# Gate matrix of a PEER layer: the key-1 one-hot compared and weighted in one-token vector operations instead of a vector comparison and a GpSimd product

**Trace summary.** One profiled execution on the slowest core, in us unless ns is written; L12 is line 12 of the kernel. 1 busy time (PEld: TensorE's weight loads), 2 busy tenths in 40 slices (PEclk: granted clock), 3 DMA queues, 4 the chain that ended last, 5 costly groups with the idle time before them and its releaser, 6 DMA issues.

```text
span 3209.7 us, 30807 instructions
## 1 busy us (share of the span) xinstructions
PE 2824.2 (88%) x8284; PEld 1422.4 (44%) x8284; DVE 2270.4 (71%) x4247; ACT 454.4 (14%) x767; POOL 1596.6 (50%) x1248
## 2 busy tenths in 40 slices
PE   5998999999876166649999999999999999999996
PEld 3444565654433155524444444444444444444442
DVE  4202222218999699927888888888888887988878
ACT  1102454540000022210000001000010000010000
POOL 0000222322544566626766666666656666766663
PEclk9999999999988588879999999999999999999998
DMA  4111000000000024599999999999999999999995
GB/s 175 54 38 72 26 13 13 26 7 33 27 20 1 0 85 125 157 311 381 408 408 409 402 402 390 408 402 405 390 398 408 408 402 395 396 399 408 402 406 217
DMA packets 281808, 788.61 MB, mean 246 GB/s; under 512 B 22672, under 2 KB 88976, under 8 KB 281744
## 3 DMA queue, kind: packets, MB, share of 16 engines
q0 software_dynamic: 148608, 541.13, 42.8%
q1 hardware_dynamic: 93568, 141.56, 12.4%
q10 hardware_dynamic: 39568, 105.27, 8.6%
HBM read 741.74 MB, written 46.14 MB: 245 GB/s over the span
## 4 chain that ended last, share of the span: by engine, by line
PE 69%; issue 14%; DVE 6%; POOL 5%; DMA 2%; ACT 2%; DVEq 0%; ACTq 0%; POOLq 0%; SPq 0%
PE bank L967 27%; PE bank L956 26%; PE bank L769 5%; DVE arena L1199 4%; POOL arena L492 3%; PE bank L855 3%; PE bank L817 2%; PE bank L794 2%; POOL arena L496 1%; DMA arena<-in_peer_u,idx_u 1%; PE bank L834 1%; PE bank L824 1%; DMA gates_scratch<-arena 1%; PE bank L827 1%; ACT arena L600 1%
## 5 line engine op out<-in xcount | busy, mean ns | idle before, releaser
L956 PE MATMUL bank<-arena 128*128 128x512 f32 x2048 | 903.9, 594 | 39.9 <-DMA arena<-in_u_tiles 39.9
L967 PE MATMUL bank<-arena 128*128 128x512 f32 x2048 | 901.7, 593 | 6.6 <-DVE arena L1249 6.6
L527 POOL DMA_INDIRECT arena<-in_peer_u,idx_u x512 | 568.5, 1110 | 499.7 <-DVE arena L1232 345.9
L1232 DVE SCALAR_TENSOR_TENSOR arena<-arena 128x1024 f32<-128x1024 f32 x512 | 624.5, 1224 | 167.7 <-DMA arena<-in_peer_u,idx_u 146.4
L1240 DVE SCALAR_TENSOR_TENSOR arena<-arena,act_g 128x1024 f32 (+1 forms) x512 | 659.7, 1289 | 8.9 <-DVE act_g L1224 8.0
L532 POOL DMA_INDIRECT arena<-in_peer_v,idx_v x512 | 571.1, 1115 | 164.9 <-issue 140.7
L956 PEld LDWEIGHTS bank<-arena 128*128 128x128 f32 x2048 | 390.5, 191 | 532.7 <-issue 491.4
L967 PEld LDWEIGHTS bank<-arena 128*128 128x128 f32 x2048 | 390.0, 190 | 498.3 <-issue 490.4
L724 ACT ACTIVATE arena<-bank 128x512 f32<-128x512 f32 x128 | 76.4, 597 | 1533.4 <-PE bank L956 1532.9
L1255 DVE TENSOR_TENSOR arena<-arena,bank 128x512 f32<-128x512 f32 x256 | 170.6, 680 | 127.7 <-PE bank L967 127.7
L1199 DVE TENSOR_TENSOR arena<-iota_k,arena 128x1024 f32<-128x1024 f32 x128 | 252.5, 2049 | 3.5 <-ACT arena L677 3.5
(11 more groups left out here) (133 smaller groups left out, 2134.7 us busy)
## 6 DMA issues: line engine op xcount, KB each, us to landing
arena<-in_u_tiles ACTq DMA_DIRECT2D x128, 512.0 KB, 6.8
arena<-in_peer_v SPq DMA_DIRECT2D x32, 2048.0 KB, 15.5
gates_scratch<-arena SPq DMA_DIRECT2D x8, 4096.0 KB, 22.9
arena<-gates_scratch ACTq DMA_DIRECT2D x128, 256.0 KB, 8.3
arena<-in_wq_chunks SPq DMA_DIRECT2D x16, 512.0 KB, 3.3
arena<-in_peer_u,idx_u POOLq DMA_INDIRECT x512, 9.3
arena<-in_peer_v,idx_v POOLq DMA_INDIRECT x512, 9.7
arena<-in_x SPq DMA_DIRECT2D x8, 512.0 KB, 4.0
```

Source lines behind the costliest of these rows:

```text
L527: pool.indirect_dma_start(u_ring[:, k % U_RING, :], None, peer_u, bass.IndirectOffsetOnAxis(ap=idx_u[:, u_par, k:k + 1], axis=0)).then_inc ...
L956: mm = pe.matmul(bank[:, q % 2, :], ut_ring[:, q % 2, c, :], hT[:, c, DT:SEQ], start=(c == 0), stop=(c == DCH - 1))
L967: mm = pe.matmul(bank[:, 2 + o % OUT_RING, :], act_ring[:, s, cols(o // 2)], vt_ring[:, s, cols(o % 2, HALF)], start=(q == 0), stop=(q == ...
L1232: dve.scalar_tensor_tensor(row, row, 1.0, of_block(x1_all, b), ALU.mult, ALU.mult, accum_out=hid[:, par, k:k + 1]).then_inc(u_free, 1)
```

**Timings so far.**

| | us |
|---|---|
| median of 3 runs | 3212.9 (3209.34 to 3212.95) |
| the profiled execution, its own time | 3211.36 |
| its span in the trace | 3209.7 |
| DVE busy in the span | 2270.4 (71%) |
| PE busy | 2824.2 (88%) |
| POOL busy | 1596.6 (50%) |
| from the first comparison at L1199 to the end of the last product at L506 | 254.27 |

**Reference program.**

```python
q = (xt @ w_query).reshape(T, PEER_HEADS, 2, PEER_HALF_DIM)
scores = jnp.einsum('thpc,pnc->thpn', q, sub_keys)
top_s, top_i = lax.top_k(scores, PEER_TOPK)          # per half of the key
...
best_s, best_pos = lax.top_k(cand_s, PEER_TOPK)      # of 256 sums
expert_idx = jnp.take_along_axis(cand_i, best_pos, axis=-1)   # key1 * 128 + key2
gate = jax.nn.softmax(best_s, axis=-1)
...
hid = jnp.einsum('td,thkd->thk', xb, u_table[idx])
act = jax.nn.gelu(hid, approximate=False) * g
out = jnp.einsum('thk,thkd->td', act, v_table[idx])
```

**Modification.** The key-2 one-hot stays a comparison of 1024 elements. The key-1 one-hot of a batch is made by eight `tensor_scalar` operations, one a token, of 128 elements each: `iota_k` compared with the token's key-1 number and the result multiplied by the token's gate, both read as one scalar per partition from `pick_rows`. The last of the eight raises `key1_gated`. GpSimd's loop of this stage goes, and so does `key1_ready`. The 64 batches on DVE are written out instead of run in a hardware loop, and in a batch key 2 now comes first.

```diff
-        key1_ready = sem("key1_hot_ready")
...
-            def gate_batch(t, par):
-                pool.wait_ge(key1_ready, t + 1)
-                pool.tensor_tensor(key1_hot[:, par], key1_hot[:, par], per_token(2, t),
-                                   ALU.mult).then_inc(key1_gated, 1)
-
-            with pool.Fori(0, BATCHES // HOT_RING) as i:
-                for slot in range(HOT_RING):
-                    gate_batch(HOT_RING * i + slot, slot)
...
-            def hot_batch(t, par):
-                for r, hot, ready in ((0, key1_hot, key1_ready), (1, key2_hot, key2_ready)):
-                    dve.tensor_tensor(hot[:, par], iota_k[:].unsqueeze(1).unsqueeze(1).broadcast_to([P, BATCH // 4, 4, N_KEYS]),
-                                      per_token(r, t), ALU.is_equal).then_inc(ready, 1)
-
-            for slot in range(HOT_RING):
-                hot_batch(slot, slot)
-            with dve.Fori(1, BATCHES // HOT_RING) as i:
-                for slot in range(HOT_RING):
-                    dve.wait_ge(gates_done, HOT_RING * (i - 1) + slot + 1)
-                    hot_batch(HOT_RING * i + slot, slot)
+            def hot_batch(t, slot):
+                dve.tensor_tensor(key2_hot[:, slot], iota_k[:].unsqueeze(1).unsqueeze(1).broadcast_to([P, BATCH // 4, 4, N_KEYS]),
+                                  per_token(1, t), ALU.is_equal).then_inc(key2_ready, 1)
+                for k in range(BATCH):
+                    m = dve.tensor_scalar(key1_hot[:, slot, k // 4, k % 4, :], iota_k[:], pick_rows[:, 0, t * BATCH + k:t * BATCH + k + 1],
+                                          pick_rows[:, 2, t * BATCH + k:t * BATCH + k + 1], ALU.is_equal, ALU.mult)
+                m.then_inc(key1_gated, 1)
+
+            for t in range(BATCHES):
+                need(dve, gates_done, t - HOT_RING + 1)
+                hot_batch(t, t % HOT_RING)
```

**Forecast.** DVE, taking turns with GpSimd, was taken to bound the gate stage at 254.27 us; 1.14 + 8 x 0.266 = 3.27 us a batch, times 64, gives 209.1, 45 us sooner: 3168 us, range 3130 to 3206.

**After the run.** Change in run time: -1.6%.

The changed kernel takes 3161.1 us (median of 4 runs, 3159.7 to 3162.2) against 3212.9 (4 runs, 3209.3 to 3213.7): ratio 0.984, interval 0.983 to 0.986, so 51.8 us faster. The forecast was 3168, 45 us faster. The span of the profiled execution is 3158.1 us, 51.6 less than before.

A forecast was written before the change was run, and what follows sets the result against it.

The forecast's parts named there:

- What bounds the stage: Gate stage before: DVE sets the pace at 3.97 us a batch, its second comparison taking turns with GpSimd's 2.71 us product.
- The key-2 comparison, 1.14 us: DVE, once a batch: 1.222 us alone less 0.084 overlap, so 1.14 us.
- The short operation, 0.266 us: One-token key-1 operation on DVE: 227 + 123 = 350 ns in the record, less 84 overlap, 266 from start to start.
- What comes behind keeps its length: After the last gated batch: TensorE's last batch 2.62 us, ScalarE's copies and the last stores stay as long as before.
- What was costed at nothing: Gate stage: TensorE (2.44 us a batch), ScalarE (1.09), stores and reload, and the written-out loop were taken to add nothing.
- The loop written out: DVE's 576 operations in a row: taken as free, with up to 14 us for two code stalls left in the range.
- Stores and reload: Stage end: a 52.2 us block exceeds 30.5 + 12.9 = 43.4 us, so last stores don't meet the x1 reload.
- rival 2: Short operations on DVE: scalar reads hide wholly (TensorE bounds, 156 us stage, 3119 total) or half (3137); chance 13%.
- to wait for DVE ahead of most batches: Expected sign in the profile after: PE waiting for DVE ahead of most batches of the gate stage.
- rival 1: Short operations lose the fast form, one element a cycle: 331 ns, 3.79 us a batch, 3201 us total; chance 14%.
- rival 4: Short operations lose fast form and overlap: 416 ns, 4.55 us a batch, 37 us slower, 3250 total; chance 6%.
- rival 3: Short operations keep the fast form without overlap: 350 ns, 4.02 us a batch, 3 us slower, no difference; chance 7%.

The follow-up runs named there:

- two kernels: Kernel before without GpSimd's product, gates left out: 3105.8 us; changed kernel with immediate scalars in the short operations, key 1 and gates left out: 3101.6 us.
- 2.23: Changed kernel with immediate scalars in the eight short operations, leaving out key 1 and gates: 3101.6 us.
- 3.41: Changed kernel with three DVE operations of 1024 elements (compare key 1, compare key 2, multiply) in place of the short ones: 3175.1 us, ratio to before 0.988.
- 2.86: Changed kernel with ScalarE making the key-2 one-hot of three of the eight tokens: 3139.6 us, ratio to before 0.977.
- 4.35: Changed kernel with one-scalar key-1 comparisons of 128 elements on DVE and the product back on GpSimd: 3236.2 us, 22 above before.
- 4.76 us a batch: Changed kernel plus an unrelated GpSimd subtraction of 1024 elements once a batch, for which no batch waits: 3260.2 us, 99 above the changed kernel.

**Why the prediction came out as it did.**

- **What bounds the stage.** Right in kind: DVE was busy throughout because GpSimd's product and its second comparison took turns, and without the product all comparisons last 1.22. Wrong in numbers that the sum did not use: 2.71 us is not the product's own time but a stretched 1.90, and the comparison beside it lasts about 2.88 in the record, where 2.75 was worked out.
- **The key-2 comparison, 1.14 us.** Met.
- **The short operation, 0.266 us, the mis-sized term.** Measured 0.255: 0.345 in the record for 0.350, and an overlap of 0.090 for 0.084. Over 512 operations that is 5.6 us, which explains the 5.0 between the predicted 209.1 and the measured 204.1 us. From start to start both parts were slightly too large: 137 ns with immediates, where 143 was worked out, and 118 for the two scalars, where L1056 gave 123. In the record the first was too large (213 for 227) and the second too small (132 for 123), so that the 350 came out nearer than its parts.
- **What comes behind keeps its length.** The last batch's matmuls took 2.05 in place of 2.62 us, as the clock no longer falls there, 0.6 us more gained. The stores kept their 30.5, and the rest is 1.0 us shorter. Together 45.2 + 5.0 + 0.6 + 1.0 = 51.8, and the stage began 0.1 us later (1110.66 for 1110.53), against 51.6 in the span.
- **What was costed at nothing.** The loop written out: shown, with the loop kept the time is the same. The new order in a batch, key 2 first, was not tested by itself. Stores and reload: at 3.19 us a batch the reload starts at 1297.47 and, with its 12.9 us, has landed before the last stores at 1317.98. At 2.23 they meet, which costs 4.9 us where 4.4 was worked out. TensorE: covered, but its price was wrong. I carried its mean of before, 2.44 us a batch, into rival 2 as the next bound; with batches closer together it needs 132.3 / 64 = 2.07. Rival 2's 156 us would have been 143 to 145, as two kernels showed. TensorE was also to wait for DVE ahead of most batches; it does wait for about 1 us, but the profile names ScalarE's copies for 50.1 of 74.5 us, for the reason given above.
- **The rivals.** The slow form (rivals 1 and 4) is excluded by the 65 ns that a second tensor adds, lost overlap (rivals 3 and 4) by the 0.255 from start to start. Hidden scalar reads (rival 2) are excluded by 213, 279, 345.
- **The rules of the Trainium skill.** The 58 cycles of the Trainium skill ("VectorE: DVE Perf Modes", TRN2 errata) gave an estimate of 127 ns for the short operation. With immediates, where no scalar is read from memory, it takes 137 from start to start, so the rule is near for that distance, and short by the 118 ns of two scalar reads for the form used here. The doubled rate of the perf-mode tier table on the same page of the Trainium skill agrees with the trace: 65 ns between the two forms, where half of 133 is 66. The advice of the Trainium skill against small tiles (the same page, TRN2 errata) holds in kind: eight short operations cost 2.05 us, one comparison of 1024 elements 1.14. They win here since they also do the multiplication, and a large comparison and a large multiplication are 2.27.

**What to carry to other kernels.**

Where GpSimd and the vector engine both work on tensors in SBUF, add their times before you call it overlap: here 1.6 to 1.7 of the 1.9 us of every GpSimd operation came on top of the vector engine's work, whether the one needed the other's result or not. In such a stretch recorded durations can be stretched on either engine, so they are no prices. Moving GpSimd's work to the vector engine can win even though that engine sets the pace; giving ScalarE a part of the vector engine's own work won another 21.5 us. Price a one-token operation by its scalars as well: each one read from memory cost 59 ns from start to start, nearly as much as the 128 elements at twice the rate (66, an estimate from the rows above).

**What the hardware showed beyond the expected.**

TensorE's granted clock rose when its work came closer together, though its work stayed the same. In the stage it did 512 matmuls of the same size in every kernel; the granted clock was 0.85 at 3.97 us a batch, and 0.99 at 3.41, 3.19, 2.86 and 2.23, with no more batches of 3.78 us. At 4.54 us a batch, in the kernel in which the product runs alone, it was 0.80. The next two rows are the kernels at 4.35 and at 4.76 us a batch, with 0.78 and 0.75, so among the three slowest the clock does not simply follow the distance:

```profile
1116.40:1404.40 288.00, 169.23 (x1008) 154.45 (x1008) 148.71 (x126) 68.27 (x126) 121.26 (x64) 0.80 0.35 102
```
```profile
1115.00:1380.00 265.00, 164.88 (x970) 151.16 (x971) 265.00 (x551) 65.12 (x120) 164.87 (x61) 0.78 0.38 111
```
```profile
1115.00:1410.00 295.00, 178.33 (x992) 163.81 (x992) 295.00 (x558) 67.11 (x124) 119.61 (x62) 0.75 0.34 100
```

So the time that a waiting TensorE shows is not what it needs once it is fed: 171 us where the product runs alone, 159 before, 132 after, for 512 matmuls each (the groups of L942, L942 and L931). Why the clock fell where it did was not tested by itself.
